# Sixteen gate units instead of twelve in the first phase of a gated pooling and retention step, with three moved pieces of work

**Profiler page.** One profiled execution on the slowest core, in us unless ns is written; L12 is line 12 of the kernel. 1 busy time (PEld: TensorE's weight loads), 2 busy tenths in 40 slices (PEclk: granted clock), 3 DMA queues, 4 the chain that ended last, 5 costly groups with the idle time before them and its releaser, 6 DMA issues.

```text
span 941.2 us, 18710 instructions
## 1 busy us (share of the span) xinstructions
PE 909.5 (97%) x7794; PEld 872.8 (93%) x7794; DVE 538.6 (57%) x755; ACT 417.5 (44%) x518; POOL 54.9 (6%) x38
## 2 busy tenths in 40 slices
PE   3799999999999999999999999999999999999997
PEld 1688899999999999999999999999999999999997
DVE  3667664666756676675847553355534443455554
ACT  3323364655646465564635434443533433343330
POOL 0000000010110101011021220000000000000000
PEclk8799999999999999999999999999999999999999
DMA  9999968484857658485764545667766667645535
GB/s 373 419 418 418 417 240 302 157 310 163 310 192 264 229 184 311 159 312 190 261 248 168 194 156 209 243 212 289 283 246 250 221 225 269 227 176 179 180 134 185
DMA packets 43321, 233.48 MB, mean 248 GB/s; under 512 B 9088, under 2 KB 14080, under 8 KB 17792
## 3 DMA queue, kind: packets, MB, share of 16 engines
q1 hardware_dynamic: 43264, 232.64, 67.3%
HBM read 218.78 MB, written 13.84 MB: 247 GB/s over the span
## 4 chain that ended last, share of the span: by engine, by line
PE 91%; DVE 5%; DMA 2%; issue 1%; ACT 1%; SPq 0%; DVEq 0%; ACTq 0%
PE bank L413 25%; PE bank L414 24%; PE bank L415 24%; PE bank L462 3%; PE bank L387 3%; PE bank L463 3%; PE bank L464 3%; DVE s_t L1132 2%; DMA ada_ring<-ada 2%; DVE w_lo L993 2%; PE bank L397 2%; PE bank L585 1%; PE bank L523 1%; PE bank L548 1%; DVE raw L1380 0%
## 5 line engine op out<-in xcount | busy, mean ns | idle before, releaser
L413 PE MATMUL bank<-h_hi,w_hi 128*128 128x264 f32 x1344 | 386.2, 287 | 3.2 <-DVE w_lo L993 3.0
L414 PE MATMUL bank<-h_lo,w_hi 128*128 128x264 f32 x1344 | 380.9, 283 | 0.0
L415 PE MATMUL bank<-h_hi,w_lo 128*128 128x264 f32 x1344 | 380.6, 283 | 0.0
L993 DVE TENSOR_TENSOR w_lo<-raw,w_hi 128x2048 fp32r<-128x2048 f32 x123 | 281.4, 2288 | 149.1 <-PE bank L415 142.7
L413 PEld LDWEIGHTS bank<-h_hi,w_hi 128*128 128x128 f32 x1344 | 253.2, 188 | 8.7 <-ACT work L739 6.4
L414 PEld LDWEIGHTS bank<-h_lo,w_hi 128*128 128x128 f32 x1344 | 253.3, 189 | 0.3
L415 PEld LDWEIGHTS bank<-h_hi,w_lo 128*128 128x128 f32 x1344 | 252.0, 188 | 0.0
L675 ACT ACTIVATE w_hi<-raw 128x2048 fp32r<-128x2048 f32 x124 | 237.3, 1913 | 33.0 <-PE bank L415 18.4
L413 PE MATMUL bank<-yb_hi,w_hi 128*128 128x264 f32 x256 | 73.2, 286 | 0.0
L413 PE MATMUL bank<-m_hi,w_hi 128*128 128x264 f32 x256 | 72.7, 284 | 0.0
L415 PE MATMUL bank<-yb_hi,w_lo 128*128 128x264 f32 x256 | 72.6, 284 | 0.0
(11 more groups left out here) (180 smaller groups left out, 1110.8 us busy)
## 6 DMA issues: line engine op xcount, KB each, us to landing
raw<-stream SPq DMA_DIRECT2D x124, 1024.0 KB, 4.9
ada_ring<-ada SPq DMA_DIRECT2D x32, 1024.0 KB, 13.2
gate_ring<-ada SPq DMA_DIRECT2D x16, 1024.0 KB, 6.5
raw<-first_w SPq DMA_DIRECT2D x16, 768.0 KB, 10.3
s_t<-sret SPq DMA_DIRECT2D x8, 1024.0 KB, 7.0
v_all<-v_dram SPq DMA_DIRECT2D x8, 1024.0 KB, 5.4
nret_s<-s_t SPq DMA_DIRECT2D x8, 1024.0 KB, 7.9
x_t<-xT SPq DMA_DIRECT2D x1, 2112.0 KB, 7.7
```

Of the source, the lines that this page charges most:

```text
L413: pe.matmul(out, wh[:, cols], hi[:, k, :], start=(k == 0), stop=False)
L414: pe.matmul(out, wh[:, cols], lo[:, k, :], start=False, stop=False)
L415: mm = pe.matmul(out, wl[:, cols], hi[:, k, :], start=False, stop=(k == depth - 1))
L993: dve.tensor_tensor(lo, raw[:, c % 3, :], hi.bitcast(f32), ALU.subtract).then_inc(lo_ready, 1)
```

**Old kernel.**

| | before |
|---|---|
| median of three runs | 943.73 us |
| the profiled execution | 943.0 us, span 941.2 us |
| PE busy | 909.5 us (97%) |
| VectorE busy | 538.6 us (57%) |
| ScalarE busy | 417.5 us (44%) |
| moved by DMA | 233.48 MB, 248 GB/s over the span |
| chain that ended last | PE 91%, DVE 5%, DMA 2% |
| matmuls of a unit, L413, L414, L415 | 287, 283, 283 ns each |
| 16 loads of slices | 768 KB each |

**Task.**

```python
mod = silu(c) @ ada_w + ada_b; shift, scale, gate = split(mod, 3)
h = rmsnorm(x, g_pre) * (1 + scale) + shift
a_x, a_g, q, k, v, b_g = split(h @ w_in)
y_a = pool_mixer(a_x) * silu(a_g)            # sliding means over 2, 4, 8, 16 positions
y_b = groupnorm(retention(rotary(q), rotary(k), v)) * silu(b_g)   # 8 heads, state carried
g_a, g_b = split(sigmoid(h @ w_merge + b_merge), 2)
out = rmsnorm((g_a * (y_a @ w_a_proj) + g_b * (y_b @ w_b_proj)) @ w_out, g_post)
y = x + gate * out                            # also returned: the new pooling and retention states
```

**Patch.** Sixteen units of w_merge go through the first phase: five with a bank of their own, eleven through TV and SC in turn. A slice has eight units and 1 MB. The merge has four units fewer, and its loops are written out over 32 visits. The matmul that sums the squares of x comes after the second ada unit instead of the fourth, and the first four ada loads come ahead of the first slice. VectorE forms the first h before it splits the first slice. In a head both halves of the state update stand at its end. Four matmuls that pick four columns each by the identity become four transposes of 128 columns. Some tiles change places in SBUF. The core of the diff:

```diff
+FIRST = 16
+OWN = 5
+OWN_IN, IN = (3, 2), (8, 8)
 SLICES = 16
-SLICE = 6 * 256
-
-
-COND_VISITS = ((0, 3), (1, 3), (2, 1), (2, 4), (3, 3), (4, 3), (5, 1), (5, 4))
-
+
+
+COND_VISITS = (3, 7, 11, 14, 18, 22, 26, 29)
+
+
+def through(j, b):
+
+    return (FIRST - OWN) * (j // 2) + (IN[0] - OWN_IN[0]) * (j % 2) + b
+
+
+def sliced(j):
+
+    return through(j, IN[j % 2] - OWN_IN[j % 2])
 
 
...
@@ -223,7 +234,8 @@
         ys_ready = sem("ys_ready")
 
 
-        FIRST_BANK = [P[0], P[1], O1, ST, O0, SC]
+        FIRST_BANK = [P[0], P[1], O1, ST, O0]
+        THROUGH = [TV, SC]
         x_late = raw[:, 0:2, :]
...
@@ -242,7 +254,7 @@
                 if j >= 3:
                     sp.wait_ge(lo_ready, j - 2)
                 slot = (j + 2) % 3
-                sp.dma_start(raw[:, slot, 0:SLICE], first_w[j]).then_inc(raw_loaded[slot], 16)
+                sp.dma_start(raw[:, slot, :], first_w[j]).then_inc(raw_loaded[slot], 16)
 
             def load_ada(p, slots):
...
             for p in range(8):
-                load_ada(p, (0, 1))
-                load_slice(2 * p)
-                load_ada(p, (2, 3))
+                if p == 0:
+                    load_ada(p, range(4))
+                    load_slice(0)
+                else:
+                    load_ada(p, (0, 1))
+                    load_slice(2 * p)
+                    load_ada(p, (2, 3))
                 load_slice(2 * p + 1)
             for c in range(3):
...
                     u = 4 * p + s
+                    if u == 2:
+                        pe.wait_ge(x_sum, KT // 2)
+                        pe.matmul(O0[:, 0:NT], ones[:, :], osum[:, :], start=True, stop=True).then_inc(x_ms, 1)
                     pe.wait_ge(ada_loaded[u % 8], 16 * (u // 8) + 16)
                     ada_slot(s, ada_ring[:, u % 8, :]).then_inc(ada_used, 1)
...
 
-            def slice_pair(j, u):
+            def own(j, u):
 
                 p = j // 2
-                if u == 0:
-                    pe.wait_ge(lo_ready, j + 1)
-                    pe.wait_ge(h_lo_ready, p + 1)
-                mm = slice_unit(j, u, FIRST_BANK[3 * (j % 2) + u][:, 0:NT], p == 0, p == 7)
+                mm = slice_unit(j, u, FIRST_BANK[OWN_IN[0] * (j % 2) + u][:, 0:NT], p == 0, p == 7)
                 if p == 7:
                     mm.then_inc(first_done, 1)
-                pe.wait_ge(sums_taken, 3 * j + u)
-                slice_unit(j, 3 + u, TV[:, 0:NT], True, True).then_inc(slice_sums, 1)
+
+            def pass_through(j, b):
+
+                n = through(j, b)
+                if b == 0:
+                    pe.wait_ge(lo_ready, j + 1)
+                    pe.wait_ge(h_lo_ready, j // 2 + 1)
+                if n >= 2:
+                    pe.wait_ge(sums_taken, n - 1)
+                slice_unit(j, OWN_IN[j % 2] + b, THROUGH[n % 2][:, 0:NT], True, True).then_inc(slice_sums, 1)
+
+            def even_slice(j):
+                pass_through(j, 0)
+                own(j, 0)
+                pass_through(j, 1)
+                pass_through(j, 2)
+                own(j, 1)
+                pass_through(j, 3)
+                own(j, 2)
+                pass_through(j, 4)
+
+            def odd_slice(j, between=None):
+                pass_through(j, 0)
+                own(j, 0)
+                if between is not None:
+                    select(between)
+                pass_through(j, 1)
+                pass_through(j, 2)
+                own(j, 1)
+                for b in range(3, 6):
+                    pass_through(j, b)
 
             ada_phase(0)
-            pe.wait_ge(x_sum, KT // 2)
-            pe.matmul(O0[:, 0:NT], ones[:, :], osum[:, :], start=True, stop=True).then_inc(x_ms, 1)
             select(0)
             for p in range(7):
-                for u in range(3):
-                    slice_pair(2 * p, u)
+                even_slice(2 * p)
                 ada_phase(p + 1)
-                slice_pair(2 * p + 1, 0)
-                select(p + 1)
-                slice_pair(2 * p + 1, 1)
-                slice_pair(2 * p + 1, 2)
-            for j in (14, 15):
-                for u in range(3):
-                    slice_pair(j, u)
+                odd_slice(2 * p + 1, between=p + 1)
+            even_slice(14)
+            odd_slice(15)
 
 
...
                 for n in range(4):
-                    mm = pe.matmul(ST[:, 4 * n:4 * n + 4], scm[:, 128 * n:128 * n + 128], ident[:, 0:128:32],
-                                   start=True, stop=True)
+                    mm = pe.transpose(ST[:, 128 * n:128 * n + 128], scm[:, 128 * n:128 * n + 128], ident[:, :])
                 mm.then_inc(step_d, 1)
 
             def e_step(g):
...
-            for it in range(6):
-                for c in range(6):
-                    if it >= 1 and c % 3 < 2:
-                        project(12 + it, c, h_hi, h_lo, after_ya=True)
-                    else:
-                        project(12 + it, c, yb_hi, yb_lo, after_ya=True)
...
+                if q >= FIRST // 2 and (q - FIRST // 2) % 3 < 2:
+                    project(12, q, h_hi, h_lo, after_ya=True)
+                else:
+                    project(12, q, yb_hi, yb_lo, after_ya=True)
+                if q in COND_VISITS:
...
             def split_slice(j):
                 slot = (j + 2) % 3
                 act.wait_ge(raw_loaded[slot], 16 * (j // 3) + 16)
                 if j >= 3:
-                    act.wait_ge(slice_sums, 3 * (j - 3) + 3)
-                act.activation(w_hi[:, slot, 0:SLICE], raw[:, slot, 0:SLICE], ACT.Copy).then_inc(hi_ready, 1)
+                    act.wait_ge(slice_sums, sliced(j - 3))
+                act.activation(w_hi[:, slot, :], raw[:, slot, :], ACT.Copy).then_inc(hi_ready, 1)
...
             def sigmoid(u):
 
                 n, bias = u // 2, V_BMERGE + 16 * (u % 2) + u // 2
-                if u < FIRST // 2:
+                if u < OWN:
                     act.wait_ge(first_done, u + 1)
                     src = FIRST_BANK[u][:, 0:NT]
                 else:
-                    act.wait_ge(sums_taken, 42 + u - FIRST // 2 + 1)
-                    src = gate_sum[:, u - FIRST // 2, :]
+                    act.wait_ge(sums_taken, through(14, u - OWN + 1))
+                    src = gate_sum[:, u - OWN, :]
                 act.activation(gate_sig[:, u, :], src, ACT.Sigmoid, bias=vecs[:, bias:bias + 1]).then_inc(sig_ready, 1)
 
             act.wait_ge(x_ms, 1)
             act.activation(rstd[:, :], O0[:, 0:NT], ACT.Sqrt, bias=eps_t[:, :], scale=1.0 / D_MODEL).then_inc(x_std, 1)
-            for p in range(8):
+            ada_copy(0)
+            split_slice(0)
+            split_h(0)
+            split_slice(1)
+            for p in range(1, 8):
                 split_slice(2 * p)
                 ada_copy(p)
                 split_h(p)
                 split_slice(2 * p + 1)
             split(0, 0)
-            for u in range(3):
+            for u in range(OWN_IN[0]):
                 sigmoid(u)
             split(0, 1)
-            for u in range(3, FIRST):
+            for u in range(OWN_IN[0], FIRST):
                 sigmoid(u)
             split(0, 2)
...
                 if n == 0:
                     dve.wait_ge(hi_ready, j + 1)
                     if j >= 2:
-                        dve.wait_ge(slice_sums, 3 * (j - 2) + 3)
+                        dve.wait_ge(slice_sums, sliced(j - 2))
                 cols = slice(512 * n, 512 * n + 512)
                 sub = dve.tensor_tensor(w_lo[:, j % 2, cols], raw[:, slot, cols], w_hi[:, slot, cols].bitcast(f32), ALU.subtract)
-                if n == 2:
+                if n == 3:
                     sub.then_inc(lo_ready, 1)
 
-            def take_sum(j, u):
-
-                n = 3 * j + u
-                acc = gate_sum[:, 3 * (j % 2) + u, :]
+            def take_sum(j, b):
+
+                n = through(j, b)
+                acc = gate_sum[:, through(j % 2, b), :]
+                bank = THROUGH[n % 2][:, 0:NT]
                 dve.wait_ge(slice_sums, n + 1)
-                if n < 6:
-                    dve.tensor_copy(acc, TV[:, 0:NT]).then_inc(sums_taken, 1)
+                if n < FIRST - OWN:
+                    dve.tensor_copy(acc, bank).then_inc(sums_taken, 1)
                 else:
-                    dve.wait_ge(sums_taken, n - 5)
...
 
             normalize(0)
-            for n in range(3):
+            make_h(0)
+            for n in range(4):
                 split_slice(0, n)
-            make_h(0)
             low_h(0)
             for p in range(1, 8):
-                for n in range(3):
-                    split_slice(2 * p - 1, n)
-                    take_sum(2 * p - 2, n)
+                split_slice(2 * p - 1, 0)
+                take_sum(2 * p - 2, 0)
+                split_slice(2 * p - 1, 1)
+                take_sum(2 * p - 2, 1)
+                take_sum(2 * p - 2, 2)
+                split_slice(2 * p - 1, 2)
+                take_sum(2 * p - 2, 3)
+                split_slice(2 * p - 1, 3)
```

(189 more changed lines are left out.)

3 lines of the change are left out of this document (removed).

**Outcome.** The edit saved 1.1% of the run time.

The changed kernel takes 933.37 us (median of four runs, 933.21 to 933.73), against 943.93 us for the kernel before on the same chip: ratio 0.9888, 95% interval 0.9875 to 0.9900, so 10.6 us less. The profiled execution took 933.39 us, span 931.6 us.

What follows compares the result with a forecast made beforehand. The prediction took TensorE to bound the kernel nearly everywhere. Start 4 us plus state updates 2.5 minus transposes 1 made 5.5 us off 943.7, so 938.2 us, between 934.8 and 942.2.

Steps and rivals of the forecast that it cites:

- Transposes: In the heads: 32 transposes of 128 columns, replacing matmuls of 4, were to cost about 1 us.
- Moved state updates: In the heads: the update's second half falls into VectorE's idle time, ending TensorE's seven waits for w_lo; 2.5 us saved.
- Start: Before the first slice: earlier ada unit, root and reciprocal off the path; first slice near 27.3, 4.7 us earlier, 4 counted.
- The move of units is worth about nothing: Merge to first phase: moving four units (192 matmuls) gains about nothing, since TensorE did not starve in the first phase.
- covered by what the ring held: First phase, twelve units: 13.8 us of transfers per pair against 12 us of TensorE, the difference covered by data already held.
- The pace: First phase: a pair of slices takes TensorE 12 to 12.4 us with twelve units, about 15.3 us with sixteen.
- The feared stall: First phase: VectorE's eleven sums per pair hold both through-banks, TensorE waits 1.5 us in eight pairs; about 948 us; slower: 0.08.

**Why the prediction was wrong.**

The measured time is 10.6 us below the kernel before, the forecast said 5.5. The main cause of the 10.6 us is the three moved pieces of work: the earlier first slice, the state updates at the end of a head, and the transposes. In a kernel with twelve units they bring 8.3 us (935.51 us against 943.79). The sixteen units bring 2.1 us more, and only together with the early start, which they keep from being lost to the loads.

- **Transposes: the step that failed, with the wrong sign.** The forecast charged 1 us for 32 transposes of 128 columns in place of matmuls of four, and gave no row of the trace for that price. Alone they saved 2.8 us. An fp32 matmul of four columns left two records of weight load and matmul, each of about 0.1 us, a transpose only one: a group of four took 0.81 us before and 0.35 us after. The Trainium skill, page "FP8 and Floating Point Precision", section "TensorE Precision Notes", counts four passes through the array for true fp32. The trace agrees where columns are many. Two records of a 256-column fp32 matmul took 0.43 us from start to start in the kernel before, and an estimate by the page's four passes, 4 x 256 columns at 2.4 GHz, is 0.427 us:

```profile
214.40 0.60 PE L530 MATMUL bank<-v_nat,kd 128*128 128x256 f32 x2
214.83 0.59 PE L531 MATMUL bank<-v_nat,kd 128*128 128x256 f32 x2
```

With four columns an estimate by the same four passes is 0.007 us, and such a matmul took 0.2. That the two weight loads are what is left is a reading of the records; no run varied the columns alone. Against the forecast the transposes make 3.8 us (2.8 saved instead of 1 lost), of the 5.1 us by which it missed.
- **Moved state updates: right.** The forecast gave 2.5 us for seven waits of TensorE, since the second half of the update would fall into VectorE's idle time. Alone they saved 3.0 us, and VectorE was still idle for 2.35 us after them. (The row that it named for the half's 2.4 us is of the first half, at 215.50 us, which stood at the head's end already; the half that moved took 2.40 us there too, at 223.73 us.)
- **Start: mechanism right, and the size on the low side.** The forecast put the first slice at 27.3 us, 4.7 us earlier, and counted 4 us; it began at 27.18 instead of 31.98, 4.8 us earlier. Putting the old start back into the full change, which moved its first slice from 27.18 to 33.19 us, cost 5.7 us.
- **"The move of units is worth about nothing": right by itself, wrong as a term beside the start.** It is 23.6 us more in the first phase and 22.0 less in the merge, and with the old start the sixteen-unit kernel was no faster than the parts without it. But the early start is worth 1.8 us alone with twelve units. A pair of slices then asks for 5.77 MB, 13.8 us of transfers, while TensorE had done it in 13.2 us in the kernel before, and it waited for the fourth ada unit in one pair after the other. With sixteen units a pair takes TensorE 16.05 us against 15.0 us of loads. The forecast had both transfer times, called the first "covered by what the ring held", and did not ask what an earlier start does to that reserve. The reserve landed while TensorE stood idle, and starting 5 us earlier spends it. So the 4 us counted for the start hold only in the kernel with sixteen units; there the forecast was right to add them, without having seen why. That part was luck.
- **The pace was underrated.** A pair was put at 12 to 12.4 us of TensorE with twelve units and 15.3 with sixteen, and took 13.2 and 16.05. The 12 us came from 30 matmuls of one line in a stretch of 15 us, which is longer than a pair; the pairs' own starts, 13.2 us apart (54.11 to 120.24 us over five), give the pace. It did not hurt: the slack against the loads was larger than thought.
- **The feared stall did not come.** The forecast's strongest way to the other side was 1.5 us of waiting in each of eight pairs, because eleven sums a pair on VectorE hold both banks (it gave that about 948 us; its own terms, 12 lost and 7 gained, make 948.7). They held nothing up: with VectorE busy for 42.0 of 56 us in the middle of the phase, TensorE had no gap. The move's cost came elsewhere, 0.9 us at the end of the phase and 1.3 us in the merge. There ScalarE had waited 7.94 us, until 669.36 us, for a weight load; that this load set the wait is read from the trace and was not tried.

**What to carry to other kernels.**

In a phase that streams data, compare two rates per round: what the engine needs and what the loads need. If the loads are slower and only a reserve hides it, an earlier start buys little (here 1.8 us for a start 5.6 us earlier) until the round has more work per byte (then 5.7 us); the two changes have to be made together, and their gains don't add.

In this kernel an fp32 matmul of four columns had two weight loads and took 0.2 us, a transpose of 128 columns had one and took 0.09 us. When only some columns of a transposed tile are wanted, one transpose of all of them can be cheaper: look at the count of records and at the time to the next instruction, not at the columns.

Work of an engine that is not the bottleneck costs by where it stands: moved ahead of a wait in which VectorE was idle for 4.64 us anyway, the same 2.4 us a head became free, and the kernel 3.0 us faster.

**What the runs showed of the hardware.**

The granted clock of TensorE stood at half, 1.2 GHz, in a stretch of the start, and not in the same one from kernel to kernel. In the kernel before it was at half from 18.7 to 35.8 us, in the kernel after from 24.9 to 31.7 us, once TensorE had waited for h_lo from 22.7 us on. The windows of the kernel after:

```profile
12.00:24.00 12.00, 9.06 (x70) 3.46 (x62) 8.39 (x21) 7.04 (x9) 0.00 (x0) 1.00 1.01 421
24.00:47.00 23.00, 19.82 (x178) 18.08 (x179) 16.26 (x36) 7.20 (x6) 0.00 (x0) 0.85 1.01 419
```

In the kernel before the same windows had 0.78 and 0.74. It would be easy to put this down to the new order at the start. Two runs that leave the start as in the kernel before speak against it: with the state updates moved alone the windows had 1.00 and 0.78, and with the transposes alone 1.00 and 1.00:

```profile
12.00:24.00 12.00, 8.52 (x66) 2.91 (x66) 4.71 (x13) 4.50 (x6) 0.00 (x0) 1.00 1.02 421
24.00:47.00 23.00, 16.21 (x148) 13.99 (x148) 14.88 (x32) 7.76 (x9) 0.00 (x0) 1.00 1.01 420
```

Nor does the granted clock tell the pace there. In that run the matmuls of the first slice still followed each other every 0.22 us up to 35.0 us, and every 0.12 us afterwards, with the granted clock at 1.00 all along. The last ada unit of the start took 1.93 us in the kernel before at 0.50 and 1.94 us with the transposes alone at 1.00; an ada unit in the middle of the phase takes 1.07 us. So at the start of a kernel the spacing of the matmuls has to be read beside the clock, and what sets it there stays open.

It moved the time little between these two kernels: the slices' matmuls 0.22 us apart lasted from 31.98 to 35.8 us before and from 27.18 to 31.7 us after, 3.8 and 4.5 us.
